# Routed expert loops in pairs of units with two y buffers, gathers freed from the stores, and two norms with earlier squares

## The edit

Pairs: GpSimd, ScalarE and TensorE count the routed units of a layer in pairs, rounded up. The units of a pair have a y buffer each (`yout[0]`, `yout[1]`), and a buffer is written again when its own store of the pair before has landed. With an odd count a last half pair copies and stores what is in PSUM to a unit of `y_rows` that nobody reads. GpSimd issues a gather when TensorE has turned the rows before and the last gather has landed, ahead of the store. The weights keep six slots in the same order; their places are only computed by helpers.

Norms 1 and 4: ScalarE squares each tile as soon as its residual update is done, GpSimd adds tiles 0 to 6, and TensorE multiplies ones with that sum and with the eighth tile (four matmuls). The square root is taken per half, and the samples' part of the norm comes after the prompt's first half. In norm 4 the squares go to another buffer (`hq`).

```diff
-TABLE = MAXUNIT + 1
+TABLE = MAXUNIT + 2
...
+        rows, hbt, *yout = (arena[:, i * 512:(i + 1) * 512] for i in range(4))
+        hbt = hbt.rearrange("p (j n) -> p j n", j=4)
...
+        RING = 6
+
+        def place_of(l, k):
+
+            return (L[l]["base"] + k) % 6
+
+        def parts_of(l, k):
+
+            return ((W[:, place_of(l, k), :], 0),)
+
+        def chunk(l, k, i):
+
+            for part, first in parts_of(l, k):
+                if 0 <= i * 512 - first < part.shape[1]:
+                    return part[:, i * 512 - first:i * 512 - first + 512]
+
+        def landing(l, k):
+
+            at = place_of(l, k)
+            return slot_in[at], L[l]["counts"][at] + 16 * (k // RING + 1)
...
+        def squares_at(k):
+
+            return hT if k == 1 else hq
...
+                if k in (1, 4):
+                    seven, eighth = (squares_at(k)[:, t, :, :] for t in (0, DT - 1))
+                    pe.wait_ge(seven_summed, k // 3 + 1)
+                    for a in range(2):
+                        mm(g[:, a, 0:HALF], ones, seven[:, a, :], True, False)
+                    pe.wait_ge(sq_ready, (k - (k > 3)) * DT + DT)
+                    for a in range(2):
+                        last = mm(g[:, a, 0:HALF], ones, eighth[:, a, :], False, True)
+                    last.then_inc(group_done, 1)
+                    return
...
+                if k not in (1, 4):
+                    pe.wait_ge(hs_ready, k + 1)
...
+                    if i == 4:
+                        pe.wait_ge(hs_ready, nk + 1)
...
-                    wg, wu, wd = (W[:, (base + 3 * e + j) % 6, :].rearrange("p (t n) -> p t n", n=(FE, FE, D)[j])
-                                  for j in range(3))
-                    slots = [(base + 3 * e + j) % 6 for j in range(3)]
-                    landed_at = [slot_count[i] + 16 * ((3 * e + j) // 6 + 1) for j, i in enumerate(slots)]
-                    w_in = [slot_in[i] for i in slots]
-                    pe.wait_ge(w_in[0], landed_at[0])
+                    w_in = [landing(l, 3 * e + j) for j in range(3)]
+                    pe.wait_ge(*w_in[0])
                     pe.wait_ge(s["hb_ready"], b + 1)
-                    project_chunk(psG, wg, 0).then_inc(s["gate_done"], 1)
-                    pe.wait_ge(w_in[1], landed_at[1])
-                    project_chunk(psU, wu, 0).then_inc(s["up_done"], 1)
+                    project_chunk(psG, 3 * e, 0).then_inc(s["gate_done"], 1)
+                    pe.wait_ge(*w_in[1])
+                    project_chunk(psU, 3 * e + 1, 0).then_inc(s["up_done"], 1)
                     pe.wait_ge(s["sg_ready"], b * 2 + 1)
-                    project_chunk(psG, wg, 1).then_inc(s["gate_done"], 1)
+                    project_chunk(psG, 3 * e, 1).then_inc(s["gate_done"], 1)
                     pe.wait_ge(s["hid_ready"], b * 2 + 1)
                     turn_hid(0)
-                    project_chunk(psU, wu, 1).then_inc(s["up_done"], 1)
+                    project_chunk(psU, 3 * e + 1, 1).then_inc(s["up_done"], 1)
                     pe.wait_ge(s["gathered"], b * 16 + 32)
                     turn_rows()
                     pe.wait_ge(s["hid_ready"], b * 2 + 2)
                     pe.wait_ge(s["hidT_ready"], b * 2 + 1)
                     turn_hid(1)
-                    pe.wait_ge(w_in[2], landed_at[2])
+                    pe.wait_ge(*w_in[2])
                     pe.wait_ge(s["yout_ready"], b + 1)
                     for c in range(2):
                         pe.wait_ge(s["hidT_ready"], b * 2 + (c + 1))
                         for h in range(2):
                             for d in range(2):
                                 last = mm(psY[UNIT * d:UNIT * d + UNIT, :],
-                                          hidT[:, c, h * UNIT:h * UNIT + UNIT], wd[:, 2 * h + c, d * 512:(d + 1) * 512],
+                                          hidT[:, c, h * UNIT:h * UNIT + UNIT], chunk(l, 3 * e + 2, 2 * (2 * h + c) + d),
...
-                pe.wait_ge(s["yout_ready"], hi + 1)
+                    slot_count[i] += 16 * NE * 3 // RING
+                pe.wait_ge(s["y_done"], hi)
+                pe.sem_inc(s["gate_done"], 2)
+                pe.sem_inc(s["th_done"], 1)
+                pe.sem_inc(s["y_done"], 1)
+                pe.wait_ge(s["route_ready"], 2)
+                pairs = pe.value_load(units[0:1, NE:NE + 1], min_val=NE // 2, max_val=MAXUNIT // 2)
+                pe.wait_ge(s["yout_ready"], pairs * 2 + 1)
...
-                    act.wait_ge(x_updated, x_need)
+                    sq_at = squares_at(k) if k in (1, 4) else hT
                     for t in range(DT):
-                        act.activation(hT[:, t, :, :], xT[:, t, :, :], ACT.Square,
+                        act.wait_ge(x_updated, x_need - DT + t + 1 if k in (1, 4) else x_need)
+                        act.activation(sq_at[:, t, :, :], xT[:, t, :, :], ACT.Square,
                                        scale=D ** -0.5).then_inc(sq_ready, 1)
                     g = grp(("ss", k))
-                    act.activation(rs[:, :, :], xw(g), ACT.Sqrt, bias=cst("eps")).then_inc(freed, 1)
+                    for a in range(2):
+                        last = act.activation(rs[:, a, :], g[:, a, 0:HALF], ACT.Sqrt, bias=cst("eps"))
+                        if a == 0:
+                            last.then_inc(rms_ready, 1)
+                    last.then_inc(freed, 1)
...
+                def unit(b, u, nth):
 
                     for c in range(2):
                         act.wait_ge(s["gate_done"], b * 2 + (c + 1))
                         act.activation(sg[:, c * P:(c + 1) * P], psG[:, c * P:(c + 1) * P], ACT.Silu).then_inc(s["sg_ready"], 1)
                     copy_rows(b + 2)
                     act.wait_ge(s["y_done"], b + 1)
-                    if not first:
-                        act.wait_ge(s["y_free"], b)
-                    cp(ysb[0][:, 0:512], psY).then_inc(s["yout_ready"], 1)
+                    if nth is not None:
+                        act.wait_ge(s["stored"][u], nth * 16)
+                    cp(yout[u], psY).then_inc(s["yout_ready"], 1)
 
 
                 act.sem_inc(s["yout_ready"], 1)
                 act.wait_ge(s["rows_out"][0], 48)
                 act.wait_ge(s["rows_out"][1], 32)
                 copy_rows(1)
-                unit(0, first=True)
-                act.wait_ge(s["route_ready"], 1)
-                total = act.value_load(units[0:1, NE - 1:NE], min_val=NE, max_val=MAXUNIT)
-                with act.Fori(1, total) as b:
-                    unit(b)
+                for u in range(2):
+                    unit(u, u, None)
+                act.wait_ge(s["route_ready"], 2)
+                pairs = act.value_load(units[0:1, NE:NE + 1], min_val=NE // 2, max_val=MAXUNIT // 2)
+                with act.Fori(1, pairs) as it:
+                    for u in range(2):
+                        unit(it * 2 + u, u, it)
...
+                samples_last = k in (1, 4)
+                if not samples_last:
+                    norm_samples(k, shift, g8, modulated, same_x, out)
+                for a in range(2):
+                    if not same_x:
+                        if a == 0:
+                            dve.wait_ge(rms_ready, (0, 1, 2, 2, 3, 4)[k] + 1)
+                        else:
+                            act_took(("ss", k))
+                        link(dve.reciprocal(rs[:, a, 0:HP], rs[:, a, 0:HP]))
+                    for t in range(DT):
+                        scale = acol[:, t, 0:1] if modulated else g8[:, t:t + 1]
+                        stt(out[:, t, a, 0:HP], xT[:, t, a, 0:HP], scale, rs[:, a, 0:HP],
+                            ALU.mult, ALU.mult).then_inc(h_scaled, 1)
+                    if a == 0 and samples_last:
+                        norm_samples(k, shift, g8, modulated, same_x, out)
+
+            def norm_samples(k, shift, g8, modulated, same_x, out):
...
-                for a in range(2):
-                    if not same_x:
-                        link(dve.reciprocal(rs[:, a, 0:HP], rs[:, a, 0:HP]))
-                    for t in range(DT):
-                        scale = acol[:, t, 0:1] if modulated else g8[:, t:t + 1]
-                        stt(out[:, t, a, 0:HP], xT[:, t, a, 0:HP], scale, rs[:, a, 0:HP],
-                            ALU.mult, ALU.mult).then_inc(h_scaled, 1)
...
-                ts(units[0:1, NE:NE + 1], run[0:1, NE - 1:NE], -1.0, None, ALU.add)
...
+                link(ts(over8[0:1, 0, 0:1], run[0:1, NE - 1:NE], 0.5, None, ALU.mult))
+                link(tt(first[0:1, :], wide(over8[0:1, 0, 0:1], [1, NE]), cst("iota16")[0:1, :], ALU.is_gt))
+                link(dve.tensor_reduce(over8[0:1, 0, 1:2], first[0:1, :], AX.X, ALU.add))
+                dve.tensor_copy(units[0:1, NE:NE + 1], over8[0:1, 0, 1:2]).then_inc(s["route_ready"], 1)
...
+            def sum_squares(k):
+
+                sq_at = squares_at(k)
+                flat4 = lambda t: sq_at[:, t, :, :].rearrange("p a b -> p (a b)")
```

(117 more changed lines are left out.)

## What the kernel has to compute

```python
def moe_ffn(h, router_w, router_bias, w_gate, w_up, w_down, ws_gate, ws_up, ws_down):
    t = h.reshape(B * S, D)
    scores = jax.nn.sigmoid((t @ router_w).astype(jnp.float32))
    ...        # best of 4 groups, then the top 2 of its 4 experts -> gates
    hid = jax.nn.silu(jnp.einsum('td,edf->tef', t, w_gate)) * jnp.einsum('td,edf->tef', t, w_up)
    hid = hid * gates.astype(hid.dtype)[..., None]
    routed = jnp.einsum('tef,efd->td', hid, w_down)
    shared = (jax.nn.silu(t @ ws_gate) * (t @ ws_up)) @ ws_down
    return (routed + shared).reshape(B, S, D)

# in every layer (rmsnorm: x * rsqrt(mean(x * x) + EPS) * g):
x = x + g1[:, None, :] * y
h = modulate(rmsnorm(x, P['norm_ffn_g'][l]), sh2, sc2)
x = x + g2[:, None, :] * moe_ffn(h, ...)
```

## Where the time went without the edit

| what | value |
|---|---|
| median of 3 executions | 1798.76 us (1790.31 to 1802.14) |
| profiled execution: time, span | 1798.56 us, 1797.0 us |
| granted TensorE clock, mean | 0.946 |
| TensorE busy | 1611.2 us, 90% |
| VectorE, ScalarE, GpSimd busy | 466.0, 305.0, 191.9 us |
| chain that ended last | TensorE 50%, DMA 34% (`y_rows<-arena` 32%) |
| TensorE's gate and up matmuls, idle before them on ScalarE's line 1205 (the silu) | 19.5 us |
| 2 MB expert weights, issue to landing (gate, up, down) | 15.4, 19.3, 19.2 us |
| y store of 256 KB, issue to landing | 12.2 us |
| fullest of the page's 40 slices, at 808 to 898 us | 389 and 382 GB/s |
| turns of hidden values on TensorE (two for each unit) | 92, of them 44 in the first loop |
| gate weights issued in the first loop, last eight | at 738.50, 772.14, 784.05, 800.03, 818.36, 834.50, 852.44, 870.51 us |

### Profiler output for the unedited kernel

How to read it: one execution, slowest core, us unless ns; L and a number is a source line. 1 busy time by engine, 2 the same in 40 slices (tenths; PEclk the granted TensorE clock), 3 DMA queues, 4 the chain that set the end, 5 groups by cost and what they waited for, 6 DMA issues and landing times.

```text
span 1797.0 us, 30729 instructions
## 1 busy us (share of the span) xinstructions
PE 1611.2 (90%) x12539; PEld 1191.9 (66%) x12539; DVE 466.0 (26%) x1212; ACT 305.0 (17%) x601; POOL 191.9 (11%) x289
## 2 busy tenths in 40 slices
PE   5999999999989899888857999989899898989876
PEld 4868768687668666666546766557787666666654
DVE  3224042250541000001025445451240000000015
ACT  3120110201140111111014223230130111111013
POOL 0100000000002111111020220000002111111120
PEclk9999999999999989999987999998989999999996
DMA  9956382664841968889952330107214868888942
GB/s 355 364 170 235 122 282 94 220 232 155 300 184 46 368 241 301 313 316 389 382 191 88 106 86 1 30 1 281 94 48 159 289 232 300 318 302 323 385 137 94
DMA packets 209333, 383.40 MB, mean 213 GB/s; under 512 B 30799, under 2 KB 77829, under 8 KB 209102
## 3 DMA queue, kind: packets, MB, share of 16 engines
q1 hardware_dynamic: 161300, 325.36, 49.9%
q0 software_dynamic: 35232, 39.76, 7.0%
q10 hardware_dynamic: 12698, 16.75, 2.7%
HBM read 348.83 MB, written 32.77 MB: 212 GB/s over the span
## 4 chain that ended last, share of the span: by engine, by line
PE 50%; DMA 34%; DVE 6%; issue 5%; POOL 2%; ACT 1%; POOLq 1%; DVEq 0%; SPq 0%; ACTq 0%
PE PS L413 47%; DMA y_rows<-arena 32%; POOL arena L1934 1%; DVE xT L1715 1%; DMA arena<-y_rows,didx 1%; PE PS L457 1%; DVE rs L1427 1%; DVE hT L1430 1%; PE PS L668 1%; PE PS L1012 1%; DVE wring L1788 1%; DMA arena<-x_sample 1%; DVE arena L1696 0%; POOL idxc L1930 0%; DVE arena L1874 0%
## 5 line engine op out<-in xcount | busy, mean ns | idle before, releaser
L413 PE MATMUL PS<-wring,arena 128*64 128x128 f32 (+4 forms) x7136 | 550.7, 317 | 23.1 <-ACT arena L1205 19.5
L413 PEld LDWEIGHTS PS<-wring,arena 128*64 128x64 f32 (+2 forms) x7136 | 389.6, 137 | 166.8 <-issue 128.9
L413 PE MATMUL PS<-hT,wring 128*128 128x260 f32 (+2 forms) x1696 | 371.7, 385 | 10.6 <-ACT hT L1125 9.9
L413 PEld LDWEIGHTS PS<-hT,wring 128*128 128x128 f32 (+1 forms) x1696 | 315.4, 191 | 63.9 <-issue 14.5
L1080 ACT ACTIVATE arena<-PS 128x512 f32<-128x512 f32 (+4 forms) x132 | 86.6, 658 | 756.9 <-PE PS L413 285.4
L1673 DVE TENSOR_TENSOR arena<-arena,PS 128x128 f32<-128x128 f32 x92 | 26.5, 288 | 381.2 <-PE PS L413 273.2
L413 PE MATMUL PS<-arena 128*128 128x128 f32 (+5 forms) x512 | 100.6, 397 | 2.2 <-DVE arena L1505 1.3
L413 PE MATMUL PS<-arena,wring 128*128 128x260 f32 (+1 forms) x448 | 95.4, 393 | 0.4 <-DVE arena L1756 0.4
L413 PEld LDWEIGHTS PS<-arena 128*128 128x128 f32 (+1 forms) x512 | 69.7, 199 | 36.4 <-issue 23.3
L413 PEld LDWEIGHTS PS<-arena,wring 128*128 128x128 f32 (+1 forms) x448 | 77.7, 186 | 16.8 <-issue 4.7
L735 PE MATMUL PS<-shape_tables_sb,arena 128*128 128x128 f32 x192 | 34.3, 305 | 56.1 <-DMA arena<-h_rows,idxc 54.1
(11 more groups left out here) (270 smaller groups left out, 1326.0 us busy)
## 6 DMA issues: line engine op xcount, KB each, us to landing
wring<-moe_w_gate SPq DMA_DIRECT2D x32, 2048.0 KB, 15.4
wring<-moe_w_up SPq DMA_DIRECT2D x32, 2048.0 KB, 19.3
wring<-moe_w_down SPq DMA_DIRECT2D x32, 2048.0 KB, 19.2
wring<-w_ada SPq DMA_DIRECT2D x24, 2048.0 KB, 14.0
wring<-ret_w_in SPq DMA_DIRECT2D x16, 1024.0 KB, 8.1
y_rows<-arena POOLq DMA_DIRECT2D x62, 256.0 KB, 12.2
wring<-state_ret SPq DMA_DIRECT2D x8, 1024.0 KB, 11.8
out_state_s<-wring ACTq DMA_DIRECT2D x8, 1024.0 KB, 11.0
```

The lines of the kernel that those rows point to most:

```text
L413: return pe.matmul(out, lhsT=lhsT, rhs=rhs, start=start, stop=stop)
```

## A guess before measuring

It took TensorE in the routed loops to be bound by a chain through the one y buffer and the GpSimd queue. 1799 - 62 (loops) - 14 (norms) = about 1723 us; it said 1726, 8 in 10 within 1692 to 1757.

## Measured

The edit saved 4.4% of the run time.

The changed kernel takes 1716.71 us (median of 4 executions, 1714.28 to 1721.53) against 1795.35 us before (1790.31 to 1802.14): a ratio of 0.956, 95% interval 0.952 to 0.961. The profiled executions have spans of 1797.0 and 1720.0 us, 77.0 us apart.

The account below looks back on a forecast made before the run.

Parts of the forecast that it names:

- The loops' term: Two routed loops: removing TensorE's waits gains some 22 us in the first and some 40 in the second, 62 in all.
- The weights as next limit: Routed loops: weight loads limit next, 283 and 280 us at 385 GB/s; an expert takes 16.3 us, a unit about 12.7.
- the size of the wait: Routed loops: TensorE idle 114.1 us in 46 instances before turning rows; with 19.5 us for silu, at most about 134 us.
- The norms' term: Norms 1 and 4: less work behind the last residual update gains about 6 + 1 us each, 14 us in all.
- The way to slower: Routed loops: gathers queue behind stores in flight, stalling TensorE 3.5 us a unit, with lower clock: about 1830 us; slower 0.02.

## Looking back

### Why the prediction was right in its sum, and wrong in its reading of the idle time

**Main cause.** Before the change GpSimd's instructions ran in a closed round: wait until the y store has landed (about 12.3 us), copy an index, issue the gather, issue the next store. From store to store these rounds took 15.1 us on average (11.3 to 18.6), and a unit's instructions on TensorE take 11.77, or 15.62 with a shared product of 3.85 us behind them. The loops ran near the round's pace: 677.9 us for 46 units are 14.7 us each, ten shared products among them. After the change it is 610.4 us, 13.3 each. The change takes the landing out of the round. With only that wait put back (gather behind the landed store, both buffers kept) the kernel took 1790.27 us, 0.999 of the kernel before: 73.6 of the 78.6 us are gone, and its loops take 681.6 us, 71.2 us more than in the changed kernel. What is left of the gain belongs to the norms. The second buffer by itself is worth nothing, and yet it's needed: with one buffer and free gathers the kernel took 1759.74 us, so 43 us are lost. Two stores in flight are only a part of what it buys. With two buffers and free gathers, but stores issued one after the other, the kernel took 1731.62 us, 15 us more than the changed one. The other 28 us are the difference to one buffer, where ScalarE's copy of y, and the silu behind it, wait for the landing too: TensorE stood idle for the silu for 33.3 us there, and with the serial stores the silu isn't among its waits in the loops. This split is by subtraction; no run separates ScalarE's wait alone.

**The loops' term came out near, and how is open.** The prediction said 22 us for the first loop and 40 for the second; measured were 24.7 and 42.8. It put a unit without waits at about 12.7 us and named weight loads that can't keep up where experts have one unit each, and gave the two figures by hand. Undisturbed units follow each other after 11.77 us. At this pace, with five shared products of 3.85 us each, the 22 and 24 units take 278.2 and 301.7 us, so the loops could have gained 48.3 and 49.7 us; the changed loops stand 23.6 and 6.9 us above it. The 12.7 us are right only as an average with the shared products spread over the units (12.6 us). As the time of a unit alone they are 0.9 us too many and give 298.7 and 324.0 us, which leaves at most 27.8 and 27.4 us to gain, and 40 us for the second loop can't come from them. The prediction doesn't say which it meant. In the second reading that figure was luck.

**The weights as next limit: shown in the second loop, read from the trace in the first.** TensorE's two largest waits in the changed kernel, over the whole span (the first is for the weighted sums behind the loops, the second for weights inside them):

```profile
PE PS L855 <- DVE arena L1762: 31.2, 10, 11.8
PE PS L443 <- DMA wring<-moe_w_up: 20.7, 6, 4.1
```

Busy time in the first loop of the changed kernel, its first part and its last, where nearly every expert has one unit (the last columns are granted clock, DMA share and GB/s):

```profile
770.00:880.70 110.70, 95.37 (x1010) 72.51 (x1007) 10.42 (x36) 10.78 (x25) 12.27 (x18) 0.91 1.00 370
579.00:770.00 191.00, 188.86 (x2360) 141.97 (x2362) 19.62 (x67) 27.12 (x62) 31.86 (x47) 1.00 0.94 341
```

In the last 110 us the DMA engines are busy throughout (1.00) and TensorE is idle for 15.3 us, at a mean clock of 0.91. In the part before, TensorE is idle for 2.1 us in 191. The prediction said that the stretch with one unit for each expert gains little, and so it was. The last seven steps from one turn of rows to the next took 116.6 us before the change and 118.7 after it, the fifteen ahead of them 209.5 and 182.8: the whole gain of this loop lies in the fifteen. The last six steps took 15.6 to 19.6 us each, 17.8 on average, where the prediction had 16.3 us for an expert's weights. With the second layer's weight loads halved, that layer's loop fell from 308.6 to 299.9 us and TensorE had 1.5 us of idle time in it.

**The step that failed: the size of the wait.** The prediction read 114.1 us of idle time before the turns of rows, 46 times, as time of TensorE's, and put the most that the change could give at 134 us. That view adds two rows of the profile up, the matmuls and their weight loads, which wait for the same event side by side. These are the two rows in the page of the kernel before, and 54.1 + 60.0 is 114.1:

```profile
L735 PE MATMUL PS<-shape_tables_sb,arena 128*128 128x128 f32 x192 | 34.3, 305 | 56.1 <-DMA arena<-h_rows,idxc 54.1
L735 PEld LDWEIGHTS PS<-shape_tables_sb,arena 128*128 128x128 f32 x192 | 21.8, 150 | 66.3 <-DMA arena<-h_rows,idxc 60.0
```

The waits of the matmuls alone, in the kernel before (turns of rows, transposes of the weighted sums behind the loops, gate matmuls behind the silu):

```profile
PE PS L735 <- DMA arena<-h_rows,idxc: 54.1, 21, 4.2
PE PS L811 <- DVE arena L1696: 27.3, 10, 9.5
PE PS L413 <- ACT arena L1205: 19.5, 12, 3.6
```

It was 54.1 us in 21 units, not 114.1 in 46. With the 19.5 us of the silu that makes 73.6 us, near the 75.7 us of idle TensorE found in the loops. The loops' gain of 62 us was set far below this limit, so the wrong reading did no visible harm to the sum. As a limit it was also incomplete on the other side: 16.3 us of the gain aren't idle time at all but faster matmuls. Behind a wait of 2.64 us the granted clock was 0.58 for 4.1 us; without such waits the down products of the second loop take 598 ns each where they took 665, and that loop's clock is 0.99 where it was 0.95. With only GpSimd's wait for the landing put back they took 675 ns over both loops (661 in the kernel before). This part was not foreseen.

**The norms' term was too large.** Forecast were 7 us for each of the two norms, 14 us; by the stage boundaries it was 2.0 and 6.6 us, and with both norms put back, except for the square root in two halves, the kernel took 9.5 us longer. Norm 4 did what was forecast, since its residual updates come 7.0 us apart and GpSimd's additions of 1.29 us vanish between them. In norm 1 the updates come every 1.8 us or so, and the additions can follow only every 2.1 us. From its last update to the square root it took 5.0 us, and 2.0 us in norm 4. The timeline of the changed kernel there shows why:

```profile
496.59 0.16 DVE L1507 TENSOR_TENSOR xT<-xT,tmp 128x8 f32<-128x8 f32 x1
496.62 1.28 POOL L1980 TENSOR_TENSOR hT<-hT 128x520 f32<-128x520 f32 x1 [0.83 <-ACT hT L1160]
...
498.05 3.64 PE L443 MATMUL PS<-hT,shape_tables_sb 128*128 128x260 f32 x8 [2.15 <-POOL hT L1980]
501.73 0.85 ACT L1164 ACTIVATE rs<-PS,shape_tables_sb 128x260 f32<-128x260 f32 x2 [4.31 <-PE PS L443]
```

The last addition on GpSimd ends at 497.90, 1.1 us after the last update, and the matmuls behind it find TensorE idle for 2.15 us. They take 3.64 us here, at a granted clock of 0.57; the same ones took 2.2 us at a clock of 1.00 in norm 4 (1.04 for the sum, issued ahead of the last update, and 1.14 for the eighth tile).

**The way to slower didn't come.** Gathers queued behind stores in flight were the strongest case against. In the changed kernel a gather is issued at 700.91, 9.9 us ahead of the next turn of rows at 710.78, and the gathers' median from issue to landing went only from 6.4 to 6.8 us. Over the whole of both loops TensorE's matmuls and weight loads waited 3.2 us for gathered rows.

### What to carry to other kernels

If an engine that issues DMAs also waits for one of them to land, look for the closed round in its own instructions. Here landing plus 2 us of other issues made rounds of 15.1 us on average against 11.77 us of compute, and a second buffer did nothing until the wait left the round. When idle time is read for one line, check whether the view adds matmuls and weight loads together, and compare the total with the stretch less its busy time. Add to that what the clock loses behind each wait. Before hoping for the whole of the waits, divide the bytes that a unit needs by the rate of the fullest slices: where experts had one unit each, the DMA engines were busy 0.99 to 1.00 of the time before and after, and the change gained nothing there.

### What the runs showed of the hardware

While GpSimd adds two tiles in SBUF, small VectorE additions in SBUF are held up until it ends. From the changed kernel's timeline in norm 1:

```profile
485.85 0.16 DVE L1507 TENSOR_TENSOR xT<-xT,tmp 128x8 f32<-128x8 f32 x1
...
491.01 1.29 POOL L1980 TENSOR_TENSOR hT<-hT 128x520 f32<-128x520 f32 x1 [0.83 <-ACT hT L1160]
491.11 1.21 DVE L1507 TENSOR_TENSOR xT<-xT,tmp 128x8 f32<-128x8 f32 x1
```

The same instruction takes 0.16 us alone and 1.21 us beside the addition, and both end at 492.3. The Trainium skill, page "SBUF — State Buffer", section "SBUF: two separate sides", says that a VectorE instruction with two SBUF inputs and a GpSimd instruction that reads SBUF share one port pair, and that whichever starts first holds it for its whole instruction. The trace agrees: both end together, as above. It cost little here: the eight updates of norm 1 took 13.5 us from first to last where they took 13.3.

In the kernel before, the granted clock was 0.58 for 4.1 us behind an idle time of only 2.64 us of TensorE, and 1.00 in the 5.4 us after that. The down products, which follow such waits for rows, show the price over whole kernels, all 736 of them by mean time: 661 ns before the change, 675 with GpSimd's wait for the landing put back, and 598 in the two kernels in which TensorE hardly waits for rows, the changed one and the one with a single y buffer.
